# A decoder layer in split fp32: another order of the early units, and units moved around the first layer norm and in the up projection

## The diff under test

It has three parts. The order of the early units, which is the order of loads, splits and TensorE's steps at once: key units 0 to 3 come first, the first part of x behind them, and each later query step or key step moves accordingly. Around the first layer norm: units 1 and 2 of the up projection are split by VectorE after the scale instead of ahead of the last quarter's sum, and unit 3 by both engines after the rows are kept. In the rounds of the up projection: ScalarE does one more unit ahead of each of its three other pieces of work, and VectorE puts the last unit ahead of the low part of the hidden rows. The first rounds of the query up projection are adapted to the new order.

```diff
-    order = [("kv", 0), ("kv", 1), ("x", 0), ("x", 1), ("q", 0), ("q", 1)]
-    for i in range(1, N_Q):
-        order += [("kv", i + 1), ("q", 2 * i), ("q", 2 * i + 1)]
-    order += [("kv", 5), ("kv", 6)]
-    for i in range(N_UQ):
+    order = [("kv", 0), ("kv", 1), ("kv", 2), ("kv", 3), ("x", 0), ("kv", 4), ("x", 1), ("q", 0), ("q", 1), ("kv", 5)]
+    order += [("q", i) for i in range(2, 2 * N_Q)]
+    order += [("kv", 6), ("kv", 7), ("uq", 0), ("uq", 1), ("kv", 8), ("uq", 2), ("uq", 3)]
+    for i in range(2, N_UQ):
         order += [("uq", 2 * i), ("uq", 2 * i + 1), ("kv", 7 + i)]
...
 # ScalarE, query up projection
-            split(UNIT_OF["kv", 7])
+            split(UNIT_OF["kv", 8])
             act.wait_ge(var_made, 1)
             act.activation(cq_stat[1], cq_stat[0], ACT.Sqrt).then_inc(root_made, 1)
-            split(*range(UNIT_OF["uq", 2], UNIT_OF["kv", 8] + 1))
+            split(UNIT_OF["uq", 2], UNIT_OF["uq", 3])
...
             for i in range(N_UQ):
                 ahead = UNIT_OF["uq", 4] + 3 * i
+                if i == 1:
+                    keep_query_rows(1)
+                    keep_nope(0)
+                    split(ahead, ahead + 1, ahead + 2)
+                    continue
                 split(ahead, ahead + 1)
                 keep_query_rows(i)
...
 # ScalarE, output projection and first layer norm
-                    split(*range(u + 8 * q + 6, u + 8 * q + 11))
+                    split(*range(u + 8 * q + 6, u + 8 * q + (11 if q < 3 else 10)))
                 else:
                     split(*range(u + 4, u + 11))
             swap_stats(0)
             shift_quarter(0, 3)
-            split(2 * C_UP + 3)
+            split(2 * C_UP + 2)
             root_rows(0)
             norm_rows()
...
                     act.activation(h_t[:, k:k + 4, 0, :], h_raw[:, k:k + 4, :], ACT.Copy).then_inc(h_hi, 1)
+            split(2 * C_UP + 3)
...
 # ScalarE, up projection
                 u = 2 * C_UP + 8 * j
-                split(u, u + 1)
+                split(u, u + 1, u + 2)
                 keep_up(j - 1)
-                split(u + 2, u + 3, u + 4, u + 5)
+                split(u + 3, u + 4, u + 5, u + 6)
                 relu_up(j - 1)
-                split(u + 6)
+                split(u + 7)
                 hidden_hi(j - 1)
-                split(u + 7)
...
 # VectorE, output projection and first layer norm
-                    split(*range(u + 8 * q + 6, u + 8 * q + 11))
+                    split(*range(u + 8 * q + 6, u + 8 * q + (11 if q < 3 else 9)))
                 else:
                     split(*range(u + 4, u + 11))
             add_quarter(0, 3)
-            split(2 * C_UP + 3)
             scale_rows(0)
+            split(2 * C_UP + 1, 2 * C_UP + 2)

             dve.wait_ge(h_transposed, 2)
...
+            split(2 * C_UP + 3)
...
 # VectorE, up projection
                 u = 2 * C_UP + 8 * j
-                split(*range(u, u + 6))
+                split(*range(u, u + 7))
                 square_up(j - 1)
-                split(u + 6)
+                split(u + 7)
                 hidden_lo(j - 1)
-                split(u + 7)
...
 # TensorE, early stage
-            for k in range(2):
+            for k in range(4):
                 pe.wait_ge(lo_made, UNIT_OF["kv", k] + 1)
                 for t in range(TT):
                     latent_block(k, t)
             pe.wait_ge(lo_made, UNIT_OF["x", 0] + 1)
-            rotary_key(0).then_inc(used, 1)
-            rotary_key(1).then_inc(used, 2)
+            for k in range(4):
+                rotary_key(k).then_inc(used, 2 if k == 3 else 1)
+            keys_step(4)
             query_step(0)
+            keys_step(5)
             for i in range(1, N_Q):
-                keys_step(i + 1)
                 query_step(i)
-            keys_step(5)
+            keys_step(6)
...
             fold_rows(rows[:, 0, :]).then_inc(cq_folded, 1)
-            keys_step(6)
+            keys_step(7)
...
                 up_query_step(i)
                 if i:
                     fold_queries(i - 1)
-                keys_step(7 + i)
+                if i == 0:
+                    keys_step(8)
+                if i > 1:
+                    keys_step(7 + i)
```

More of the change, by code:

```diff
@@ L743, in _ @@
             split(*range(8))
-            split(*range(8, UNIT_OF["kv", 7]))
+            split(*range(8, UNIT_OF["kv", 8]))
             dve.wait_ge(table_loaded, 16)
```

## What the kernel has to compute

```python
h = x @ w_in                                  # 2048 -> 512 (queries) + 512 (keys) + 64 (rotary key)
cq, ckv, k_rope = h[..., :512], h[..., 512:1024], h[..., 1024:]
cq, ckv = rms_norm(cq, q_norm), rms_norm(ckv, kv_norm)
q = cq @ w_uq                                 # per head 128 + 64 rotary
kv = ckv @ w_ukv                              # per head 128 key + 128 value
...                                           # rotary part, causal softmax attention
h = layer_norm(ALPHA * x + o @ w_o, g0, b0)
h = layer_norm(ALPHA * h + square(relu(h @ w1)) @ w2, g1, b1)
```

## Where the time went without the edit

| | before |
|---|---|
| time, median of 2 runs | 586.12 us (585.49 to 586.74) |
| the profiled execution's own time | 585.31 us |
| its span, slowest core | 583.5 us |
| spans of the eight cores | 577.9 to 583.5 us |
| TensorE busy | 496.5 us (85%) |
| VectorE busy | 473.8 us (81%) |
| ScalarE busy | 422.2 us (72%) |
| moved by DMA | 180.89 MB, mean 310 GB/s |

### Its profile

How to read it: one execution, slowest core, us unless ns; L and a number is a source line. 1 busy time by engine, 2 the same in 40 slices (tenths; PEclk the granted TensorE clock), 3 DMA queues, 4 the chain that set the end, 5 groups by cost and what they waited for, 6 DMA issues and landing times.

```text
span 583.5 us, 6153 instructions; the slowest of 8 cores (577.9 to 583.5 us)
## 1 busy us (share of the span) xinstructions
PE 496.5 (85%) x2178; PEld 352.5 (60%) x2178; DVE 473.8 (81%) x542; ACT 422.2 (72%) x541; POOL 1.2 (0%) x6
## 2 busy tenths in 40 slices
PE   4899999999998749888888888888999997777773
PEld 3578887789975536556555655656666564444442
DVE  3569765975799968988889898989699998778676
ACT  3558776854898758787877778788698996666662
POOL 0000000000000000000000000000000000000000
PEclk9999999999999959999999999999799999999898
DMA  8999999657899998999999999999999999999971
GB/s 213 336 338 336 338 334 344 209 190 230 281 290 333 335 338 293 291 343 340 339 341 338 334 344 336 335 341 339 344 325 328 336 341 338 331 341 339 338 241 38
DMA packets 25670, 180.89 MB, mean 310 GB/s; under 512 B 2852, under 2 KB 2852, under 8 KB 4136
## 3 DMA queue, kind: packets, MB, share of 16 engines
q1 hardware_dynamic: 25640, 180.50, 92.7%
HBM read 179.97 MB, written 0.52 MB: 309 GB/s over the span
## 4 chain that ended last, share of the span: by engine, by line
PE 33%; DVE 30%; DMA 21%; ACT 10%; issue 4%; SPq 1%; ACTq 0%
DVE parts L719 24%; DMA spare<-w_down 12%; PE bank L1060 9%; ACT parts L390 8%; PE bank L1061 6%; PE bank L1076 5%; DMA raw<-w_down 5%; DMA raw<-w_kv 4%; PE bank L1365 2%; PE bank L1049 1%; PE bank L1051 1%; PE bank L1050 1%; PE bank L1068 1%; PE bank L1084 1%; DVE hid_t L1006 1%
## 5 line engine op out<-in xcount | busy, mean ns | idle before, releaser
L719 DVE TENSOR_TENSOR parts<-raw,parts 128x1024 fp32r<-128x1024 f32 x200 | 234.8, 1219 | 47.2 <-ACT parts L390 46.9
L390 ACT ACTIVATE parts<-raw 128x1024 fp32r<-128x1024 f32 x200 | 202.5, 1052 | 44.8 <-DMA raw<-w_down 19.0
L719 DVE TENSOR_TENSOR parts<-spare,parts 128x1024 fp32r<-128x1024 f32 x114 | 133.9, 1217 | 18.0 <-ACT parts L390 17.8
L1060 PE MATMUL bank<-parts,h_t 128*128 128x512 f32 x256 | 113.1, 442 | 27.7 <-DVE parts L719 24.8
L1060 PE MATMUL bank<-parts,hid_t 128*128 128x512 f32 x256 | 115.1, 450 | 23.4 <-DVE parts L719 22.8
L390 ACT ACTIVATE parts<-spare 128x1024 fp32r<-128x1024 f32 x114 | 115.6, 1052 | 19.4 <-DMA spare<-w_down 12.5
L1061 PE MATMUL bank<-parts,hid_t 128*128 128x512 f32 x256 | 103.5, 404 | 0.0
L1061 PE MATMUL bank<-parts,h_t 128*128 128x512 f32 x256 | 102.2, 399 | 0.0
L1060 PEld LDWEIGHTS bank<-parts,hid_t 128*128 128x128 f32 x256 | 49.6, 194 | 72.6 <-DVE parts L719 59.7
L1060 PEld LDWEIGHTS bank<-parts,h_t 128*128 128x128 f32 x256 | 48.8, 191 | 71.4 <-DVE parts L719 55.3
L1061 PEld LDWEIGHTS bank<-parts,hid_t 128*128 128x128 f32 x256 | 49.9, 195 | 7.0
(11 more groups left out here) (177 smaller groups left out, 534.4 us busy)
## 6 DMA issues: line engine op xcount, KB each, us to landing
raw<-w_down SPq DMA_DIRECT2D x41, 1024.0 KB, 26.5
raw<-w_up SPq DMA_DIRECT2D x38, 1024.0 KB, 11.9
spare<-w_up SPq DMA_DIRECT2D x26, 1024.0 KB, 12.6
spare<-w_down SPq DMA_DIRECT2D x22, 1024.0 KB, 26.4
raw<-w_o SPq DMA_DIRECT2D x8, 1024.0 KB, 13.7
spare<-w_o SPq DMA_DIRECT2D x8, 1024.0 KB, 6.9
raw<-w_kv SPq DMA_DIRECT2D x7, 1024.0 KB, 22.9
raw<-w_uq SPq DMA_DIRECT2D x6, 1024.0 KB, 24.6
```

Source lines behind the costliest of these rows:

```text
L390: act.activation(high, landed_cols, ACT.Copy).then_inc(hi_made, 1)
L719: dve.tensor_tensor(low, landed_cols, high.bitcast(f32), ALU.subtract).then_inc(lo_made, 1)
L1060: pe.matmul(bank[:, b, :], left(x[:, k, :, :]), hi(u)[:, cols], start=start and i == 0, stop=False, skip_group_check=True)
```

## Measured

New time over old: 0.9954, so close to no change.

The changed kernel took 583.92 us (median of 29 runs, 581.12 to 586.62) against 586.50 us for the kernel before (28 runs). The medians are 2.6 us apart; the ratio is 0.9954 with a 95% interval of 0.9941 to 0.9966, which is 2.7 us (2.0 to 3.5), where 5.4 us had been forecast. The profiled execution took 584.77 us, its spans 576.3 to 583.0 us (577.9 to 583.5 before). All rows of "after" are of the slowest core, core 5; those of before were core 3.

A forecast was written before the change was run, and what follows sets the result against it. The prediction took TensorE to wait for units until 40 us, be full until 100 us, and the load stream to bound the rest behind attention. It summed 2.4 + 3.0 = 5.4 us off 586.1 us to 580.7 us, range 576.5 to 586.0 us.

The forecast's parts named there:

- an earlier piece of work counts only if loads start sooner: Behind attention the load stream runs at full rate and the last stretch follows it, so only earlier load starts save time.
- The early order at 2.4 us: Start-up: four key steps first remove 3.7 us of TensorE idling, 1.0 to 1.5 us returns as a wait; 2.4 us stays.
- The norm's path at 2.6 us: First layer norm: two of VectorE's five units before its last sum and one before the scale leave the path, worth 2.6 us.
- The stops behind attention, 3.0 us from the two later parts: Norm and up-projection changes only fill load idling: 2.4 us in the gap at 230 us, some 2 us around; 3.0 us counted.
- That the rounds and the norm fill one and the same stop: Shorter norm and ScalarE's up-projection order (no size of its own) can only fill remaining load idling behind attention, together 3.0 us.
- a way to the other side: Later query units delay the query path, losing the early gain; later-split up-projection units stop loads once more: 588 us.

## Afterwards

### Why the prediction was right in kind and twice too large

The change gains 2.7 us (ratio 0.9954, interval 0.9941 to 0.9966), and the main cause is that the stream of weight loads stops for less time. The stream sets the end from the layer norm on, at 338 GB/s. What a stop costs is its length less the bytes that landed in it over that rate; in the mean of the cores the stops at 100 to 160 us cost 1.7 us less (19.5 to 17.8 us) and those at 210 to 260 us 2.1 us less (4.7 to 2.6 us). Apart, the early order alone made the kernel 1.3 us faster (0.9978), the other two parts alone 2.1 us (0.9963), and all three, on the chip on which the early order ran alone, 3.5 us (0.9940, interval 0.9924 to 0.9957, which overlaps that of the main comparison).

- The step that an earlier piece of work counts only if loads start sooner: right. The up projection's rounds went from 11.4 to 9.8 us and the down projection starts 24 us sooner (396.0 to 371.9 us), and 2.7 us are in the time. With the old rounds put back into the changed kernel the down projection started 22.7 us later and the mean span was the same within 0.1 us.
- The early order at 2.4 us, TensorE's waits that go less the one that comes back: the mechanism was right, the size was not. On the slowest core both waits that had been read (2.32 and 1.36 us) went and one of 1.06 us came. But from 8 to 40 us TensorE was idle 4.2 us on that core (27.77 us busy) and 2.65 us in the mean (28.48 to 30.74 us busy on the other seven), and over all cores its waits for parts between 10 and 45 us fell from 2.6 to 1.5 us, by 1.1 us and not by 2.4. The key steps ended 1.4 us sooner in the mean (95.5 to 94.1 us), and 1.8 us sooner between kernels with and without the early order on one later chip; in the time the part alone is worth 1.3 us. The term was too large by 1.1 us. That reading one core made the error is argued: from the slowest core before to the slowest core after, the key steps did end 2.5 us sooner (96.2 to 93.7 us), while the stop at 100 to 160 us shrank by 1.2 us there (233 to 240 GB/s), so it may as well be that the lead does not reach the loads in full.
- The norm's path at 2.6 us: right. The up projection starts 3.9 us sooner (214.1 to 210.2 us in the mean), of which 1.4 us are the early order's; with the part around the norm put back it started 2.6 us later.
- The stops behind attention, 3.0 us from the two later parts: this is the other step that failed, as a term was left out of it. The two stretches of 210 to 260 us lost 4.7 us before and 2.6 us after, so 2.1 us came and not 3.0. What was not in the sum is that a split does two things: it makes the parts that TensorE waits for, and it gives back the place that the next load waits for. Moving unit 3 of the up projection from ahead of the scale to behind the kept rows is free for TensorE, but the load into its chunk's place went out at 212.4 instead of 207.8 us, and two loads with places of their own stood behind it in the queue. With unit 3 split some 4 us sooner the held load went out at 208.35 us, and the loss of 210 to 260 us was 1.8 us where the changed kernel lost 2.9 us on another chip of the same rate: the late split costs 1.1 us of loading, about what is missing from the 3.0 us. The forecast had this only as a way to the other side, not as a term. It is not the whole loss of 2.8 us at 210 to 230 us: with the early order alone, unit 3 in its old place, 2.1 us are lost there, as the old stop comes sooner and begins ahead of 230 us.
- That the rounds and the norm fill one and the same stop: right, and they do not add up. Either of the two put back alone gave 0.9951 and 0.9953, the early order without both 0.9978, and all three 0.9940, so each by itself reaches some two thirds of what both do, and within the intervals (0.9935 to 0.9966 and 0.9935 to 0.9972) perhaps all of it.

In numbers: 2.4 + 3.0 = 5.4 us were forecast, and 1.3 + 2.1 = 3.4 us were measured part by part; the main comparison has 2.7 us. The 0.7 us between them lie within the intervals and have no cause of their own here. The time of 583.9 us lay inside the range of 576.5 to 586.0 us, which was wide enough for half the gain.

What stays open is how much time the late split of unit 3 costs. The 1.1 us are of loading; the ratio of 0.9941 with unit 3 split sooner can't be told from 0.9940 and 0.9954 for the change as it is.

### What to carry to other kernels

When a stream of loads sets the end, price a change by the idle time of the stream that it removes, and look at each moved instruction for the buffer that it frees as well as for the data that it makes: "moved into idle time" holds for the engine and can be wrong for the queue. Loads that are issued in one order stand behind the first one whose place is not free, so a place that is opened early is worth nothing behind one that is opened late. A window with fixed borders also shows a stop that has only moved, so compare sums over all places where it can stand. Read the waits of a start-up stage on all cores: here the slowest one showed the largest.

### What the runs showed of the hardware

The kernel before took 586.50 us in the main comparison and 580.24 and 580.88 us on the two chips of the experiments, 1% apart. The full rate of the loads was 338 GB/s at 260 to 540 us in the first case and 341 GB/s in the second; 180.89 MB take 535.2 us at the one and 530.5 us at the other, so that by this estimate 4.7 of some 6 us lie in a rate that differs by 0.9%. A figure in us is therefore to be compared on one chip only. The Trainium skill (HBM Reference, "Specifications (TRN2)") gives each core of a pair about 358 GB/s when both stream; here, with all eight cores loading, it was 338 to 341 GB/s, 5 to 6% below, and the measurement decides.

In the first 20 us the cores differ far more: in the profiled execution of the kernel before four of the eight moved 243 to 249 GB/s and four 282 to 286 GB/s, and the four that moved less are the four with the longest spans (581.5 to 583.5 us, against 577.9 to 580.4 us). The 38 GB/s over 20 us are 2.2 us of full-rate loading, two thirds of the 3.3 us between the mean spans of the two groups (582.6 and 579.3 us). Which cores move less there changes: in the changed kernel's execution two moved 245 GB/s, cores 0 and 5, the two with the longest spans (582.0 and 583.0 us).
